# Splitting the first weight transfer and moving four turned tiles in a GLA/HGRN2 + SwiGLU step kernel

## The chip, the core and the metric

One core of one Trainium2 chip runs the whole step: one layer over 1024 new prompt tokens and 64 sample tokens (8 sequences of 8). The metric is device time in microseconds, the median of repeated executions. The core has five engines with queues of their own: PE (TensorE: matrix products and transposes; PEld is its weight load), ACT (ScalarE), DVE (VectorE), POOL (GpSimd) and SP (SyncE, which in this kernel only issues DMAs). Every wait between them is written out as a semaphore; an engine works through its own list strictly in order.

## The reference

```python
def trunk(x, s_gla, s_hgrn, norm_mix, w_in, ..., norm_ffn, w1, w3, w2, norm_final):
    m, sa, sb = mixer(rmsnorm(x, norm_mix[l]), ...)     # combined projection w_in, two gated linear mixers, w_o
    x = x + m
    x = x + swiglu(rmsnorm(x, norm_ffn[l]), w1[l], w3[l], w2[l])
    return rmsnorm(x, norm_final), ...                  # and the new states

def rmsnorm(x, g):
    y = xf * lax.rsqrt(jnp.mean(xf * xf, axis=-1, keepdims=True) + EPS) * g

def swiglu(h, w1, w3, w2):
    return (jax.nn.silu(h @ w1) * (h @ w3)) @ w2
```

All in float32, with D_MODEL = 1024 and a hidden width of 2816 in the feed-forward. Only the first projection and the start of the feed-forward are touched here.

## The kernel before

**Products in three parts.** Each float32 operand is split in two parts, hi (rounded to the matrix engine's format) and lo (the rest). A product is hi·hi + hi·lo + lo·hi, three matmuls (`three`, L1750 to L1752). For weights, ACT copies the raw unit to `whi` (`split_hi`, L698 and L699) and DVE subtracts to get `wlo` (`split_lo`, L1166 and L1169). A unit is 128 x 2048: for the first projection, eight blocks k of the model width, 256 columns each.

**Normalised and turned tiles.** A stage takes four 128-token tiles: ACT squares and sums (L726, L746), takes ln and exp for the inverse root (L704, L706), DVE scales (L1177, L1184), PE transposes block by block into PSUM (`first_turn` L1768, `turn` L1788, the 64 sample tokens L1792), ACT copies each turned block with the norm's gain to the hi part (`first_hi` L758, `turned_hi` L775, samples L779) and DVE makes the lo part (`first_lo` L1192, `turned_lo` L1203).

**The opening.** SP issues in this order: x tiles 0 and 1 (512 KB each), `con` (192 KB, identity among it), `raw0` = unit 0 (1 MB), `pv` (14 KB), x tiles 2 and 3, the sample x, `raw_one` = unit 1 (1 MB, into a part of `p_main`), then constants. ACT's list: squares of tiles 0 and 1; `split_hi(0)` in two halves once `raw0` is there; four `first_hi`, of two blocks each; squares of tiles 2 and 3; `split_hi(1)`. DVE: scale; `split_lo(0)`; four `first_lo`; scale of tiles 2 and 3; `split_lo(1)`. PE: sixteen transposes; then 48 matmuls (L1831) of unit 0 on the first 256 tokens, in three passes of 16: hi·hi, which waits for `hi_done` (the whole of `whi`) and per pair of blocks for `th_done`, then lo-weights, which wait for `lo_done`, then lo-activations, which wait for `tl_done`; then sixteen transposes of tiles 2 and 3, and unit 1, which waits for its `lo_done`.

**The feed-forward's start.** Eleven groups of 256 hidden columns; per group six steps (three token chunks by two column tiles) of `w1` and `w3` products, then the outputs. For group 0, the last normalising stage (stage 3: tokens 512 to 1023 and the samples) runs inside the first two steps, whose chunk (tokens 0 to 383) doesn't need it. PE's list is

```python
w1_step(0); w1_step(1); w3_step(0)
turn(3, 0..3)                    # banks 4 to 7
w3_step(1, 0, 3)                 # 3 of 8 blocks: 9 matmuls
turn(3, 4..8)                    # turn k waits for the lo part of turn k - 4; 8 is the samples
w3_step(1, 3)                    # 5 blocks: 15 matmuls
pe.wait_ge(tl_done, ...)         # all lo parts of stage 3
hidden(0, range(2, 6))
```

ACT's list there is: the four tiles' squares and inverse roots, `silu(0, 0)` (L1089, waits for `w3_step(0)`), nine `turned_hi`, then `split_w2`. DVE's: scale, `gate_step(0, 0)` (L1672, L1680, L1684: three instructions, after silu), nine `turned_lo`, then `wlo` of w2. ACT looks silu up in another table than ln and exp; the load (ACT_TABLE_LOAD) is not in the source, the compiler puts it in front of the instruction that needs it.

Of the kernel before, what the change touches and what calls it, by code (L numbers as in the profile page):

```python
# [8 lines left out]
ACT = mybir.ActivationFunctionType  # L9
# [4 lines left out]
KT_D = D // P  # L14
# [146 lines left out]
def build(nc, x_prompt, x_sample, state_gla, state_hgrn, wstream_a, wstream_l, wstream_b, wstream_f,  # L161
          consts, pvec, w_a2, norm_final,
          y_prompt, y_sample, new_gla_p, new_hgrn_p, new_gla_s, new_hgrn_s):
    with ExitStack() as ctx:
        def sem(name):
            return ctx.enter_context(nc.semaphore(name))
# [9 lines left out]
        raw0 = tensor(ctx, "raw0", [P, 2048])  # L176
# [120 lines left out]
        x0_ld = sem("x_loaded_tile0")  # L297
        x_ld = [sem("x_loaded_tile1"), sem("x_loaded_pair1"), sem("x_loaded_sample"), sem("x_loaded_half1")]
        half_done = sem("weights_hi_first_half")
        one_ld = sem("unit_1_loaded")  # L300
        paired = sem("low_rank_parts_paired")
        xr_ld = sem("x_reloaded")
        raw0_ld, raw1_ld = sem("raw0_loaded"), sem("raw1_loaded")
# [58 lines left out]
        def _(sp):  # L362
            def load_pair(p):
                for t in (2 * p, 2 * p + 1):
                    sp.dma_start(x_res[:, PLACE[t], :], x_prompt[t * P:(t + 1) * P, :]).then_inc(
                        x_ld[p] if t else x0_ld, 16)

            load_pair(0)
            sp.dma_start(con[:, 0:C_M32], consts[:, 0:C_M32]).then_inc(id_ld, 16)
            sp.dma_start(raw0[:], wstream_a[0]).then_inc(raw0_ld, 16)  # L370
            sp.dma_start(pv[:], pvec).then_inc(pv_ld, 16)
            load_pair(1)
            sp.dma_start(x_res[0:NS, 8, :], x_sample).then_inc(x_ld[2], 16)
            sp.dma_start(raw_one, wstream_a[1]).then_inc(one_ld, 16)
# [307 lines left out]
        def _(act):  # L682
            act.preload_act_table_set("natural_log_exp_and_others")

            def split_hi(u):

                size = L_SIZE if u % HALF_UNITS == L_UNIT else 2048
                if u == 1:
                    act.wait_ge(one_ld, 16)
                else:  # L690
                    act.wait_ge(raw0_ld, 16 * max(u, 1))
                if u >= 2:
                    act.wait_ge(used, u - 1)
                s = slot_of(u)
                first = 0
                if u in IN_HALVES:
                    first = 1024
                    nc.scalar.activation(whi[s][:, 0:first], raw_of(u)[:, 0:first], ACT.Copy).then_inc(half_done, 1)  # L698
                nc.scalar.activation(whi[s][:, first:size], raw_of(u)[:, first:size], ACT.Copy).then_inc(hi_done, 1)  # L699
# [8 lines left out]
            def squares(n):  # L708

                main, samp = stage_parts(n)[:2]  # L710
                if n == 1:
                    act.wait_ge(x_ld[3], 16 * 4)
                    act.wait_ge(used, O0_UNIT)
                if n == 2:
                    act.wait_ge(on_dve, 4 * NSC)
                if n == 3:
                    act.wait_ge(ev_v, F0_UNIT + 2)
                    fold(raw1[0:NS, D:2 * D])
                cnt = tiles_before(n)
                for m, (place, rows, x, scratch) in enumerate(main):  # L720
                    if n == 1:

                        scratch = wide(junk[:])
                        if m:
                            act.wait_ge(sq_done, cnt + m)
                    nc.scalar.activation(scratch, x, ACT.Square,  # L726
                                         accum_out=ms[0:rows, place:place + 1]).then_inc(sq_done, 1)
                for m, (place, num, rows) in enumerate(row_groups(n)):
                    if m:

                        act.wait_ge(fold_dve, 1)
                        nc.scalar.activation(samp[3], samp[2], ACT.Square,
                                             accum_out=ms[0:rows, place:place + 1]).then_inc(sq_done, 1)
                    act.wait_ge(sq_done, cnt + 4 + m)
                    inverse_root(ms[0:rows, place:place + num], rs[0:rows, place:place + num],
                                 lnms_done, groups_before(n) + m + 1, rs_done)
# [138 lines left out]
            for h in range(2):  # L875
# [20 lines left out]
                if h == 0:  # L896

                    act.wait_ge(eps_set, 1)
                    first_squares(0)
                    split_hi(0)  # L900
                    act.wait_ge(pv_ld, 16)
                    for kk in range(4):
                        first_hi(0, kk)
                    first_squares(1)
                    split_hi(1)
                    first_squares(2)
                    for kk in range(4):
                        first_hi(1, kk)
                    turned_hi(0, KT_D)

                    act.wait_ge(lb_v, 1)
                    nc.scalar.activation(lbw[:, 0:2, :], lbw[:, 0:2, :], ACT.Exp).then_inc(lb_e, 1)
                    evacuate(0, 0)
                    split_hi(2)
                    evacuate(0, 1)
                else:
                    act.wait_ge(used, u0)
# [166 lines left out]
            def silu(i, st):  # L1084
                act.wait_ge(step_pe, i * 6 + (st + 1))

                act.wait_ge(gl_done, i * 6 + (st + 1))
                w = FF_CHUNKS[st // 2][1]
                nc.scalar.activation(gated[:, st % 2, 0:w], ps[:, 2 * (st % 2), 0:w], ACT.Silu).then_inc(silu_f, 1)  # L1089
# [21 lines left out]
            act.wait_ge(used, F0_UNIT)  # L1111
            nc.scalar.activation(whi[1][:], raw0[:], ACT.Copy).then_inc(hi_done, 1)
            squares(3)
            silu(0, 0)
            for k in range(KT_D + 1):
                turned_hi(3, k)
            split_w2(0)
            for st in range(1, 6):
# [38 lines left out]
        def _(dve):  # L1157
# [14 lines left out]
            def scale(n, group=0):  # L1172

                parts = [stage_parts(n)[0], [stage_parts(n)[1]]][group]
                dve.wait_ge(rs_done, groups_before(n) + group + 1)
                for place, rows, x, scratch in parts:
                    nc.vector.tensor_scalar(scratch, x, rs[0:rows, place:place + 1], None,  # L1177
                                            ALU.mult).then_inc(xn_done, 1)
# [551 lines left out]
            nc.vector.memset(x_res[NS:P, 8, :], 0.0)  # L1730
            scale(3)
            scale(3, 1)
            gate_step(0, 0)
            for k in range(KT_D + 1):
                turned_lo(3, k)
            lo_of(2, raw0, F0_UNIT + 3)
            for st in range(1, 6):
# [9 lines left out]
        def _(pe):  # L1747
# [49 lines left out]
            for h in range(2):  # L1797
# [18 lines left out]
                if h == 0:  # L1816
                    for kk in range(4):
                        first_turn(0, kk)

                    w_hi = whi[0][:].rearrange("p (k n) -> p k n", k=KT_D)  # L1820
                    w_lo = wlo[0][:].rearrange("p (k n) -> p k n", k=KT_D)
                    for m, (w, x) in enumerate(((w_hi, h_hi), (w_lo, h_hi), (w_hi, h_lo))):
                        if m == 0:
                            pe.wait_ge(hi_done, 1)
                        if m == 1:
                            pe.wait_ge(lo_done, 1)
                        for ft in range(2):
                            for k in range(KT_D):
                                if m != 1 and ft == 0 and k % 2 == 0:
                                    pe.wait_ge(tl_done if m else th_done, k // 2 + 1)  # L1830
                                nc.tensor.matmul(ps[:, 2 * ft, 0:256], w[:, k, ft * P:(ft + 1) * P], x[:, k, 0:256],  # L1831
                                                 start=(m == 0 and k == 0), stop=(m == 2 and k == KT_D - 1))
                    for kk in range(4):
                        first_turn(1, kk)
                    pe.wait_ge(lo_done, 2)
                    a_chunk(1, 0, False, (0,))
                    turn(0, KT_D)
                    a_chunk(1, 0, False, (1,))
                    pe.wait_ge(tl_done, turns_before(1))
                    a_chunk(0, 1, True)  # L1840
                    a_chunk(1, 1, True)
                else:
                    pe.wait_ge(tl_done, turns_before(2))
# [407 lines left out]
            def w3_step(st, first=0, end=KT_D):  # L2251
                ch, ft = divmod(st, 2)
                col, w = FF_CHUNKS[ch]
                a, b = slice(ft * P, (ft + 1) * P), slice(col, col + w)
                for k in range(first, end):
                    last = three(ps[:, 2 * (st % 2) + 1, 0:w], w3_hi[:, k, a], w3_lo[:, k, a],
                                 f_hi[:, k, b], f_lo[:, k, b], k == 0, k == KT_D - 1)
                if end == KT_D:
                    last.then_inc(step_pe, 1)
# [37 lines left out]
            w3_step(0)  # L2297
            for k in range(4):
                turn(3, k)
            w3_step(1, 0, 3)  # L2300
            for k in range(4, KT_D + 1):
                turn(3, k)
            w3_step(1, 3)
            pe.wait_ge(tl_done, turns_before(N_STAGES))
            hidden(0, range(2, 6))
            outputs(0)
# [87 lines left out]
```

## Time and profile before

| what | us |
|---|---|
| median of 3 runs | 1397.18 (1396.20 to 1397.42) |
| the profiled execution | 1396.33 |
| its span on the core | 1394.5 |
| PE busy, PEld busy | 1365.6, 1247.7 |
| DVE, ACT, POOL busy | 632.1, 380.9, 62.1 |
| clock granted to PE, mean | 0.993 |

The profiled execution took 1.83 us more than its span; that part lies around the program. It is 0.85 us under the median of the runs. In the views below a line of a timeline begins with the start and the length in us, then engine, source line, operation and tiles ("out<-in"), the count of instructions merged into it (xN), and in brackets how long the engine had been idle before it and what ended that.

### The profile page before, as it was taken

The page shows a single profiled execution, that of the slowest core. Times are in us where ns is not written, and L with a number is a line of the kernel's source. Part 1 is how long each engine was busy: PE and PEld are TensorE (multiplying, and loading weights), DVE is VectorE, ACT ScalarE, POOL GpSimd, SP SyncE. Part 2 cuts the span into 40 slices and gives each one's busy share as a digit, 9 for nine tenths or more (in the row PEclk, how much of TensorE's full clock was granted, in tenths as well). Part 3 has the DMA queues.
Part 4 walks back from the last instruction along what each step waited for, and adds up shares of the span by engine and source line. Part 5 has one row for each costly group of instructions (what it writes and reads, how often), then busy time and mean ns, then how long its engine had stood idle before and what let it go on. Part 6 is the DMA issues. An engine that isn't in the chain of part 4 may idle for free.

```text
span 1394.5 us, 20842 instructions
## 1 busy us (share of the span) xinstructions
PE 1365.6 (98%) x8932; PEld 1247.7 (89%) x8932; DVE 632.1 (45%) x953; ACT 380.9 (27%) x539; POOL 62.1 (4%) x105
## 2 busy tenths in 40 slices
PE   7999999998999999999999999999999999999997
PEld 6997899987878879999999999999999998989896
DVE  4324685663226665563333343424343424252527
ACT  5226355622244564351010101010102010111115
POOL 0010312000002210000000000000000000000000
PEclk9999999999999999999999999999999999999999
DMA  5622111343222113220101011010101010101003
GB/s 183 168 79 91 61 36 60 134 134 109 91 94 91 62 57 108 91 107 31 43 29 42 37 32 58 30 60 31 60 30 60 30 60 30 60 30 60 30 1 128
DMA packets 28471, 95.14 MB, mean 68 GB/s; under 512 B 2272, under 2 KB 15872, under 8 KB 19584
## 3 DMA queue, kind: packets, MB, share of 16 engines
q1 hardware_dynamic: 28416, 94.33, 19.3%
q8 instruction: 43, 0.70, 0.2%
q14 instruction: 12, 0.10, 0.0%
HBM read 86.07 MB, written 8.00 MB: 67 GB/s over the span
## 4 chain that ended last, share of the span: by engine, by line
PE 93%; DVE 3%; DMA 2%; ACT 1%; SPq 0%; issue 0%; DVEq 0%; ACTq 0%
PE ps L1750 28%; PE ps L1752 28%; PE ps L1751 28%; PE ps L1757 1%; PE ps L1758 1%; PE ps L2081 1%; PE ps L2077 1%; PE ps L1962 1%; PE ps L2064 1%; DMA x_res<-in_x_prompt 1%; DVE wlo L1169 1%; PE ps L2054 1%; DMA raw<-in_wstream_a 1%; PE ps L1788 1%; PE ps L2042 1%; PE ps L1831 1%
## 5 line engine op out<-in xcount | busy, mean ns | idle before, releaser
L1750 PE MATMUL ps<-f_hi,whi 128*128 128x384 f32 (+1 forms) x1056 | 347.9, 329 | 0.7 <-DVE f_lo L1203 0.7
L1751 PE MATMUL ps<-f_lo,whi 128*128 128x384 f32 (+1 forms) x1056 | 347.7, 329 | 0.0
L1752 PE MATMUL ps<-f_hi,wlo 128*128 128x384 f32 (+1 forms) x1056 | 347.6, 329 | 0.0
L1672 DVE TENSOR_TENSOR gated<-gated,ps 128x384 f32<-128x384 f32 (+1 forms) x66 | 35.1, 533 | 400.1 <-ACT gated L1089 400.1
L1089 ACT ACTIVATE gated<-ps 128x384 f32<-128x384 f32 (+1 forms) x66 | 31.3, 475 | 664.5 <-PE ps L1752 664.5
L1750 PEld LDWEIGHTS ps<-f_hi,whi 128*128 128x128 f32 x1056 | 198.4, 188 | 1.5 <-DVE f_lo L1203 1.0
L1751 PEld LDWEIGHTS ps<-f_lo,whi 128*128 128x128 f32 x1056 | 198.4, 188 | 0.5
L1752 PEld LDWEIGHTS ps<-f_hi,wlo 128*128 128x128 f32 x1056 | 198.4, 188 | 0.0
L1703 DVE TENSOR_TENSOR x_res<-ps,x_res 128x512 f32<-128x512 f32 x198 | 132.6, 688 | 63.8 <-PE ps L1752 63.8
L1750 PE MATMUL ps<-h_hi,whi 128*128 128x320 f32 (+2 forms) x464 | 155.6, 335 | 0.5 <-DVE h_lo L1203 0.5
L1752 PE MATMUL ps<-h_hi,wlo 128*128 128x320 f32 (+2 forms) x464 | 153.3, 330 | 0.0
L1751 PE MATMUL ps<-h_lo,whi 128*128 128x320 f32 (+2 forms) x464 | 153.2, 330 | 0.0
L1751 PE MATMUL ps<-wlo,g_hi 128*128 128x512 f32 x352 | 137.2, 390 | 0.0
L1750 PE MATMUL ps<-whi,g_hi 128*128 128x512 f32 x352 | 137.1, 390 | 0.0
L1752 PE MATMUL ps<-whi,g_lo 128*128 128x512 f32 x352 | 137.0, 389 | 0.0
L1750 PEld LDWEIGHTS ps<-h_hi,whi 128*128 128x128 f32 x464 | 87.3, 188 | 8.2 <-DVE h_lo L1203 0.7
L1752 PEld LDWEIGHTS ps<-h_hi,wlo 128*128 128x128 f32 x464 | 87.4, 188 | 7.3
L1751 PEld LDWEIGHTS ps<-h_lo,whi 128*128 128x128 f32 x464 | 87.5, 188 | 6.9
L1169 DVE TENSOR_TENSOR wlo<-raw,whi 128x2048 fp32r<-128x2048 f32 (+1 forms) x28 | 60.9, 2175 | 42.9 <-ACT whi L699 42.8
L1750 PE MATMUL ps<-whi,pr_main 128*128 128x256 f32 x256 | 75.8, 296 | 3.4 <-DVE x_res L1599 2.1
L1752 PEld LDWEIGHTS ps<-whi,g_lo 128*128 128x128 f32 x352 | 66.1, 188 | 13.9
L1750 PEld LDWEIGHTS ps<-whi,g_hi 128*128 128x128 f32 x352 | 66.1, 188 | 13.5
(277 smaller groups left out, 1842.4 us busy)
## 6 DMA issues: line engine op xcount, KB each, us to landing
raw<-in_wstream_f SPq DMA_DIRECT2D x33, 1024.0 KB, 4.8
raw<-in_wstream_a SPq DMA_DIRECT2D x19, 1024.0 KB, 4.8
raw<-in_wstream_b SPq DMA_DIRECT2D x16, 1024.0 KB, 4.8
x_res<-in_x_prompt SPq DMA_DIRECT2D x12, 512.0 KB, 5.0
out_y_prompt<-x_res SPq DMA_DIRECT2D x7, 512.0 KB, 2.6
x_res<-in_state_hgrn SPq DMA_DIRECT2D x4, 512.0 KB, 8.6
val<-in_x_prompt SPq DMA_DIRECT2D x4, 512.0 KB, 8.0
out_new_hgrn_s<-x_res SPq DMA_DIRECT2D x4, 512.0 KB, 5.0
```

What stands on the lines that cost most here:

```text
L1089: nc.scalar.activation(gated[:, st % 2, 0:w], ps[:, 2 * (st % 2), 0:w], ACT.Silu).then_inc(silu_f, 1)
L1169: nc.vector.tensor_tensor(wlo[s][:, first:size], raw_of(u)[:, first:size], whi[s][:, first:size].bitcast(F32), ALU.subtract).then_inc(lo_d ...
L1672: nc.vector.tensor_tensor(gated[:, s, 0:w], gated[:, s, 0:w], ps[:, 2 * s + 1, 0:w], ALU.mult).then_inc(gm_done, 1)
L1703: nc.vector.tensor_tensor(x, ps[:, 4 + m % 4, :], x, ALU.add).then_inc(y_dve, 1)
L1750: nc.tensor.matmul(out, a_hi, b_hi, start=first, stop=False)
L1751: nc.tensor.matmul(out, a_hi, b_lo, start=False, stop=False)
L1752: return nc.tensor.matmul(out, a_lo, b_hi, start=False, stop=last)
L1757: nc.tensor.matmul(out, a, b_hi, start=first, stop=False)
L1758: return nc.tensor.matmul(out, a, b_lo, start=False, stop=last)
L1788: last = nc.tensor.transpose(ps[:, bank, j * P:(j + 1) * P], scratch[:, k // 4, (k % 4) * P:(k % 4 + 1) * P], ident)
L1831: nc.tensor.matmul(ps[:, 2 * ft, 0:256], w[:, k, ft * P:(ft + 1) * P], x[:, k, 0:256], start=(m == 0 and k == 0), stop=(m == 2 and k == KT ...
L1962: nc.tensor.matmul(ps[:, g, :].rearrange("p (n t) -> p n t", n=4), ones, sum_place(C, g), start=True, stop=True).then_inc(ss_pe, 1)
```

## The change

Three things. SP: `pv` goes ahead of unit 0, unit 0 is loaded as two transfers of 512 KB (columns 0 to 1023, then the rest), each with a semaphore, and SP waits for the first of them before it issues x tiles 2 and 3 and all that follows. ACT and PE: unit 0 is split and used half by half: the first half's copy, two `first_hi`, the second half's copy, the other two; PE's first pass waits for the first half at block 0 and for the second at block 4. Feed-forward: four `turned_hi` go ahead of `silu(0, 0)`, four `turned_lo` ahead of `gate_step(0, 0)`, and five blocks (15 matmuls) of `w3_step(1)` instead of three (9) stand between the turns 0 to 3 and the turns 4 to 8.

```diff
-        one_ld = sem("unit_1_loaded")
+        one_ld, part_ld = sem("unit_1_loaded"), sem("unit_0_first_half_loaded")
@@ SP
             load_pair(0)
             sp.dma_start(con[:, 0:C_M32], consts[:, 0:C_M32]).then_inc(id_ld, 16)
-            sp.dma_start(raw0[:], wstream_a[0]).then_inc(raw0_ld, 16)
             sp.dma_start(pv[:], pvec).then_inc(pv_ld, 16)
+            sp.dma_start(raw0[:, 0:1024], wstream_a[0][:, 0:1024]).then_inc(part_ld, 16)
+            sp.dma_start(raw0[:, 1024:2048], wstream_a[0][:, 1024:2048]).then_inc(raw0_ld, 16)
+
+            sp.wait_ge(part_ld, 16)
             load_pair(1)
@@ ACT, opening
                     first_squares(0)
-                    split_hi(0)
+                    act.wait_ge(part_ld, 16)
+                    nc.scalar.activation(whi[0][:, 0:1024], raw0[:, 0:1024], ACT.Copy).then_inc(half_done, 1)
                     act.wait_ge(pv_ld, 16)
-                    for kk in range(4):
+                    for kk in range(2):
+                        first_hi(0, kk)
+                    act.wait_ge(raw0_ld, 16)
+                    nc.scalar.activation(whi[0][:, 1024:2048], raw0[:, 1024:2048], ACT.Copy).then_inc(hi_done, 1)
+                    for kk in range(2, 4):
                         first_hi(0, kk)
@@ ACT, feed-forward
             squares(3)
+            for k in range(4):
+                turned_hi(3, k)
             silu(0, 0)
-            for k in range(KT_D + 1):
+            for k in range(4, KT_D + 1):
                 turned_hi(3, k)
@@ DVE, feed-forward
             scale(3, 1)
+            for k in range(4):
+                turned_lo(3, k)
             gate_step(0, 0)
-            for k in range(KT_D + 1):
+            for k in range(4, KT_D + 1):
                 turned_lo(3, k)
@@ PE, opening
-                        if m == 0:
-                            pe.wait_ge(hi_done, 1)
...
+                                if m == 0 and ft == 0 and k == 0:
+                                    pe.wait_ge(half_done, 1)
+                                if m == 0 and ft == 0 and k == KT_D // 2:
+                                    pe.wait_ge(hi_done, 1)
@@ PE, feed-forward
             for k in range(4):
                 turn(3, k)
-            w3_step(1, 0, 3)
+            w3_step(1, 0, 5)
             for k in range(4, KT_D + 1):
                 turn(3, k)
-            w3_step(1, 3)
+            w3_step(1, 5)
```

## Rows read from the trace of the kernel before

**Rows 1.** The page's chain that ended last: its shares by engine.
```profile
PE 93%; DVE 3%; DMA 2%; ACT 1%; SPq 0%; issue 0%; DVEq 0%; ACTq 0%
```

**Rows 2.** Timeline, feed-forward's start, 603 to 616 us: PE.
```profile
605.75 1.91 PE L1788 MATMUL ps<-con,f_xn 128*128 128x128 f32 x16
607.41 0.42 PE L1750 MATMUL ps<-f_hi,whi 128*128 128x384 f32 x1
...
609.06 2.30 PE L1788 MATMUL ps<-con,f_xn 128*128 128x128 f32 x16
611.46 0.68 PE L1792 MATMUL ps<-con,raw 64*128 64x64 f32 x8
612.07 0.45 PE L1750 MATMUL ps<-f_hi,whi 128*128 128x384 f32 x1
...
615.64 0.44 PE L1750 MATMUL ps<-f_hi,whi 128*128 128x384 f32 x1 [0.69 <-DVE f_lo L1203]
```

**Rows 3.** Timeline, the same stretch: ACT.
```profile
603.01 1.28 ACT L1089 ACT_TABLE_LOAD   x1
605.95 0.49 ACT L1089 ACTIVATE gated<-ps 128x384 f32<-128x384 f32 x1 [1.66 <-PE ps L1752]
606.39 2.42 ACT L775 ACTIVATE f_hi<-ps,pv 128x512 fp32r<-128x512 f32 x4
609.70 2.42 ACT L775 ACTIVATE f_hi<-ps,pv 128x512 fp32r<-128x512 f32 x4 [0.89 <-PE ps L1788]
612.18 1.75 ACT L779 ACTIVATE f_hi<-ps,pv 128x64 fp32r<-128x64 f32 x8
```

**Rows 4.** Timeline, the same stretch: DVE.
```profile
606.47 0.56 DVE L1672 TENSOR_TENSOR gated<-gated,ps 128x384 f32<-128x384 f32 x1 [1.66 <-ACT gated L1089]
...
607.93 5.36 DVE L1203 SCALAR_TENSOR_TENSOR f_lo<-ps,pv,f_hi 128x512 fp32r<-128x512 f32 x8
613.96 1.63 DVE L1203 SCALAR_TENSOR_TENSOR f_lo<-ps,pv,f_hi 128x64 fp32r<-128x64 f32 x8 [0.68 <-ACT f_hi L779]
```

**Rows 5.** Timeline, ACT around another table load, at 104 us.
```profile
104.21 1.92 ACT L699 ACTIVATE whi<-raw 128x2048 fp32r<-128x2048 f32 x1 [5.66 <-DMA raw<-in_wstream_b]
106.14 1.28 ACT L953 ACT_TABLE_LOAD   x1
```

**Rows 6.** Timeline, opening, 0 to 22 us: PE, ACT, DVE and SP's issues.
```profile
0.74 0.88 SPq L365 DMA_DIRECT2D x_res<-in_x_prompt  x2
...
4.68 0.61 SPq L374 DMA_DIRECT2D p_main<-in_wstream_a  x1
...
9.05 3.65 PE L1768 MATMUL ps<-con,val 128*128 128x128 f32 x16 [9.05 <-DVE val L1184]
9.62 1.06 ACT L698 ACTIVATE whi<-raw 128x1024 fp32r<-128x1024 f32 x1 [2.16 <-DMA raw<-in_wstream_a]
...
11.53 3.01 ACT L758 ACTIVATE h_hi<-ps,pv 128x256 fp32r<-128x256 f32 x8
...
12.98 3.22 DVE L1192 SCALAR_TENSOR_TENSOR h_lo<-ps,pv,h_hi 128x256 fp32r<-128x256 f32 x8
...
17.09 1.91 ACT L699 ACTIVATE whi<-p_main 128x2048 fp32r<-128x2048 f32 x1
...
21.37 0.39 PE L1750 MATMUL ps<-h_hi,whi 128*128 128x256 f32 x1
```

**Rows 7.** Chain of waits in the opening: start, length, the transfer it waited for.
```profile
1.21 4.51 DMA x_res<-in_x_prompt
```

**Rows 8.** View of the tile p_main, 0 to 25 us: unit 1's transfer, issue to landing.
```profile
DMA to landing us min/median/max: 12.3/12.3/12.3
```

**Rows 9.** Stretches around two idle times of PE: length, busy us of PE, PEld, DVE, ACT, POOL, granted clock, DMA share, GB/s.
```profile
300.00:304.00 4.00, 1.86 (x31) 1.62 (x24) 2.91 (x9) 2.00 (x2) 0.00 (x0) 1.00 0.87 266
326.00:330.00 4.00, 3.12 (x15) 3.12 (x16) 2.24 (x4) 1.20 (x2) 0.00 (x0) 0.50 0.69 231
```

**Rows 10.** Timeline, PE: the first transposes after the second of those idle times.
```profile
326.88 1.11 PE L1788 MATMUL ps<-con,val 128*128 128x128 f32 x4 [5.99 <-DVE h_lo L1203]
```

## Prediction

> **What bounds the kernel now.** I read the page's chain of waits first: PE carries 93% of it [rows 1], so an edit moves the end only by what it adds to or takes from PE's idle time. PE's own waits came second. At the feed-forward's start there are two stretches of lost time. The turns 4 to 7 and the samples' turn take from 609.06 until the next product at 612.07 [rows 2]. Unhindered they would take less: the turns 0 to 3, the same sixteen transposes, have the next product 1.66 us behind them (605.75 to 607.41), and the samples' eight take 0.61 (611.46 to 612.07), so 2.27. The lost part is 3.01 - 2.27 = 0.74 us. The second is in front of 615.64, where PE waits for the last lo part. Products here come every (609.06 - 607.41) / 9 = 0.18 us, a little less without the first; fifteen from 612.07 take 2.72 (the first 0.29, then 0.174 each), so PE could go on at 614.79 and loses 0.85. Together 1.59 us. In the opening PE has no break that a single row shows; ACT does, 2.16 us in front of 9.62, for `raw0` [rows 6].
>
> Those are the amounts that could be won: of 1394.5 us, 0.1% in one place and a few tenths of a microsecond in the other.
>
> **Feed-forward, step by step.** ACT before: silu at 605.95, then hi of turns 0 to 3 from 606.39, 2.42 us for four [rows 3]. Turn 0 ends too late for silu to have cost anything: turn 4 begins on PE at 609.06 and its hi at 609.70, 0.64 later, after an idle stretch; turn 0 began at 605.75, and 605.75 + 0.64 = 606.39. So hi 0 to 3 stays where it is, 606.39 to 608.81. DVE gains: lo 0 starts near 607.08 instead of 607.93 [rows 4] and lo 3 ends near 609.8, at 0.67 us each (5.36 / 8).
>
> PE now puts 15 products in place of 9 between the turns, six more at 0.174: turn 4 begins at 609.06 + 1.04 = 610.10, and its hi cannot start before 610.74.
>
> ACT has from 608.81 to 610.74 for silu. What comes with it is the table load, which before ran at 603.01 under idle time. That it stays directly in front of the silu instruction and isn't drawn ahead of the copies is shown by the load at 106.14, which follows a copy at once [rows 5]; that it doesn't wait for what silu waits for is shown by its start at 603.01, 2.9 us ahead of silu. So: load 608.82 to 610.10, silu to 610.60. It just fits, ACT is free for hi 4 at 610.74, hi 4 to 7 end at 613.16.
>
> DVE: `gate_step` begins when silu ends, 610.63, and took 606.47 to 607.93 = 1.46, so lo 4 starts at 612.09 where before it started at 607.93 + 4 x 0.67 = 610.61. That is 1.48 us later. The samples' turn waits for lo 4 (four banks) and moves from 611.46 to 612.94. PE reaches it at 610.10 + 1.66 = 611.76 and stands 1.18. Behind that turn everything is a chain with no slack: hi of the samples 0.72 later (612.18 - 611.46), 613.66 to 615.41; lo 615.44 to 617.07; PE at 617.12 against 615.64. The nine products left over cover only until 615.2. PE's idle time becomes 1.18 + 1.9 = 3.07 in place of 1.59: **+1.48 us**. Bounds: with the table load off this path (silu at 608.81, lo 4 at 611.4) the chain is turn 4 + 0.64, four hi 2.42, the samples' hi 1.75, lo 1.64 and a start of 0.05: 616.6, still +0.98, because the six products were moved from behind the turns, where they covered that chain, to the front. Above, +1.6, if load and silu come 0.1 late. I take 1.48, for the load has rows of its own. PE's list of waits has none behind this place, so nothing is caught up there and, with PE's share of the chain [rows 1], all of it reaches the end.
>
> **Opening.** The path: sixteen transposes from 9.05, ending 12.70, four per step, so steps end near 10.1, 11.0, 11.8 and 12.7. ACT could only copy `raw0` from 9.62, in two halves until 11.6, and then eight hi copies, 11.53 to 14.54, 0.36 from start to start [rows 6]. In the changed order: first half copied by 9.2; hi of step 1 from 10.15, of step 2 from 11.03, free 11.74; second half, 0.95 to the next start; hi of steps 3 and 4 from 12.69, free 14.12. That is 0.26 us ahead of 14.38. DVE's lo of the first blocks is the loser: the second half's lo can't start before 12.8, where before the first lo copy started at 12.98, so the eight lo copies end at 17.15 instead of 16.20. PE's third pass, which reads them, comes at 17.5, so this is hidden; without that cover it would cost up to 0.95.
>
> What ends the opening is unit 1: ACT copies it at 17.09, DVE's subtraction ends, and PE begins at 21.37. 0.26 of gain goes through only if unit 1 is there at 16.83. Before, it was issued at 4.68 and landed 12.3 us later, 16.98 [rows 6, 8], just ahead of its use. Now its issue waits for the first half. x tile 1 landed at 1.21 + 4.51 = 5.72 [rows 7] and `raw0` at 9.62; the first half's last byte is 0.735 of the 1.26 MB between, so 5.72 + 0.58 x 3.9 = 8.0. SP issues x tile 2 at 8.05 and comes to unit 1 some 1.6 us later. The first issue of the kernel at 0.74 to `raw0`'s landing at 9.62 moved 2.31 MB in 8.9 us from empty queues; tiles 2 and 3, the sample and unit 1 are 2.36 MB, so unit 1 lands at 17.0. ACT's use: 17.05 instead of 17.09. Tiles 2 and 3 by the same measure at 13.0, ahead of their use at 14.1. **-0.05 us**, between -0.26 (unit 1 in time) and +0.9 (unit 1 at 18.0, a microsecond late). `pv` ahead of unit 0 costs its issue, 0.45 us, inside the 2.16 that ACT waits. The constants behind unit 1 and unit 2's load (now about 0.9 later, with the first subtraction) have no reader before 28 us.
>
> By the Trainium skill, DMA: Bandwidth & Descriptors, section Queues, rings and completion order, each DMA engine takes descriptors of one queue in the order of issue; the tiles behind `raw0` then take little from it, and holding them back buys nothing but an empty stretch. The trace agrees as far as it goes (0.52 MB per tile, landing 5.72 and 9.62 in order). Were the rule wrong, the first half would land nearer 7, unit 1 at 16, and the opening would give the whole -0.26.
>
> **Sum.** The profiled execution: 1396.33 (span 1394.5 and 1.83 around it). +1.48 - 0.05 = +1.43: 1397.8. It lay 0.85 under the median, so the forecast is 1397.18 + 1.43 = 1398.6, +0.10%. About 0.2%, 2.8 us, is what a measurement of this kernel can tell from no change, so this is a forecast of no change that can be measured, with the sign to slower.
>
> **Rivals.**
> - Unit 1 lands late. For it: it is now issued 5 us later, and its landing had 0.1 us to spare. Against: it has only tiles and the sample ahead of it. At 18.0: +1.48 + 0.9, 1399.6. To pass 2.8 us it would have to land at 18.4. Chance 0.10.
> - The table load isn't where I put it: +0.98 - 0.05, 1398.1. For it: the compiler places it. Against: rows 5. Chance 0.07.
> - The edit gains what stands idle, 1.59, and 0.26 in the opening: 1395.3. It needs the samples' hi and lo (3.4 us with their gaps) behind the turn to fit under nine products (1.7 us), which the rows exclude unless the samples' turn comes earlier than before. Chance 0.04.
> - Slower by more than can be overlooked: PE stands so long, 1.18 and then 1.9 us within 5.4, that its granted clock falls to half at the new start of step 2. After a wait of 5.99 us the clock was 0.50 over 326 to 330, 1.2 GHz of 2.4 [rows 9, 10]; five microseconds of work at half speed cost 2.5, giving 1401.1. Against: the stretch 300 to 304 holds 2.14 us of idle PE and shows 1.00 [rows 9], and each new wait is shorter than that. It decides only if the waits act like the 5.99. Chance 0.05. The Trainium skill, TensorE: Matmul & The Clock Gate, section Part 1: The HAM clock gate, says that the array falls back to half rate when idle; the 0.50 agrees, and taken for any gap it would give the 1401.1.
>
> **How the numbers follow.** The forecast's own case (opening -0.26 to +0.3, feed-forward 1.4 to 1.6: 1398.3 to 1399.1) has 0.70, the rivals 0.26, the unnamed 0.04. Runs of the kernel before differ by 1.2 us, so I widen each end by 0.6 or more and take in the table-load case and most of the late unit: 1397.1 to 1400.0. Slower by over 0.2% (above 1399.97): the clock 0.05, a part of the late unit 0.03, unnamed 0.01: 0.09. Faster by over 0.2% (below 1394.4): no case reaches it; 0.02 for the unnamed. Same 0.89.
>
> **What would show it.** Feed-forward: an ACT_TABLE_LOAD between the fourth and fifth hi copy; the samples' turn waiting about 1.2 us; step 2 about 1.9 us idle, put down to lo. It is wrong if these waits are under 1.6 together. Opening: ACT's first copy near 8 to 8.5, ending the 2.16 wait early; x tile 2's issue near 8; unit 1's copy between 16.8 and 17.3; PE's first product of unit 1 at 21.1 to 21.5, against 21.37. A landing of unit 1 past 17.1 shows the hold-back costing; a granted clock under 1.00 behind 617 shows the last rival.

## Result and the profile after

The changed kernel takes 1399.48 us (median of 12 runs, 1397.01 to 1402.13) against 1397.30 for the kernel before in the same series (12 runs, 1394.81 to 1398.53). The ratio is 1.0018 with a 95% interval of 1.0010 to 1.0026, so +2.5 us, between +1.4 and +3.6. It is slower, for the interval excludes no change; its middle lies just under the 0.2% that the prediction took for the least that can be told from no change. The forecast was +1.4 us.

**Feed-forward's start, after.** Timeline of the changed kernel, PE, ACT and DVE in turn, 603 to 617 us:

```profile
604.88 1.91 PE L1800 MATMUL ps<-con,f_xn 128*128 128x128 f32 x16
606.55 0.42 PE L1762 MATMUL ps<-f_hi,whi 128*128 128x384 f32 x1
...
609.24 1.91 PE L1800 MATMUL ps<-con,f_xn 128*128 128x128 f32 x16
612.13 0.68 PE L1804 MATMUL ps<-con,raw 64*128 64x64 f32 x8 [0.99 <-DVE f_lo L1213]
612.74 0.44 PE L1762 MATMUL ps<-f_hi,whi 128*128 128x384 f32 x1
616.32 0.44 PE L1762 MATMUL ps<-f_hi,whi 128*128 128x384 f32 x1 [1.72 <-DVE f_lo L1213]
```

```profile
605.52 2.42 ACT L778 ACTIVATE f_hi<-ps,pv 128x512 fp32r<-128x512 f32 x4 [3.39 <-PE ps L1800]
607.97 1.28 ACT L1097 ACT_TABLE_LOAD   x1
609.26 0.49 ACT L1097 ACTIVATE gated<-ps 128x384 f32<-128x384 f32 x1
609.88 2.42 ACT L778 ACTIVATE f_hi<-ps,pv 128x512 fp32r<-128x512 f32 x4
612.85 1.75 ACT L782 ACTIVATE f_hi<-ps,pv 128x64 fp32r<-128x64 f32 x8 [0.55 <-PE ps L1804]
```

```profile
606.24 2.73 DVE L1213 SCALAR_TENSOR_TENSOR f_lo<-ps,pv,f_hi 128x512 fp32r<-128x512 f32 x4 [2.29 <-ACT f_hi L778]
609.78 0.56 DVE L1682 TENSOR_TENSOR gated<-gated,ps 128x384 f32<-128x384 f32 x1 [0.81 <-ACT gated L1097]
...
611.24 2.72 DVE L1213 SCALAR_TENSOR_TENSOR f_lo<-ps,pv,f_hi 128x512 fp32r<-128x512 f32 x4
614.64 1.63 DVE L1213 SCALAR_TENSOR_TENSOR f_lo<-ps,pv,f_hi 128x64 fp32r<-128x64 f32 x8 [0.67 <-ACT f_hi L782]
```

Read it from turn 0, since the two kernels reach it at different times: step 2 begins 616.32 - 604.88 = 11.44 us after turn 0, before it was 615.64 - 605.75 = 9.89 [rows 2]. That is +1.55. The table load, which stood at 603.01 under ACT's idle time [rows 3], now stands between the fourth and the fifth hi copy; DVE waits for silu (0.81), its gate step runs where lo 4 could have run, and PE waits twice.

**Opening, after.** Timeline, all engines, 0 to 22 us:

```profile
8.07 0.80 SPq L365 DMA_DIRECT2D x_res<-in_x_prompt  x2
8.07 1.06 ACT L904 ACTIVATE whi<-raw 128x1024 fp32r<-128x1024 f32 x1 [0.55 <-DMA raw<-in_wstream_a]
...
9.56 0.57 SPq L377 DMA_DIRECT2D p_main<-in_wstream_a  x1
...
14.20 1.09 ACT L749 ACTIVATE val<-x_res 128x1024 f32<-128x1024 f32 x1
...
17.50 1.92 ACT L702 ACTIVATE whi<-p_main 128x2048 fp32r<-128x2048 f32 x1 [0.52 <-DMA p_main<-in_wstream_a]
...
21.81 0.39 PE L1762 MATMUL ps<-h_hi,whi 128*128 128x256 f32 x1 [0.41 <-DVE wlo L1179]
```

ACT gets the first half at 8.07 in place of 9.62 [rows 6] and is 0.18 us ahead when it turns to tiles 2 and 3 (14.20 against 14.38). Then it waits 0.52 us for unit 1, and PE's first product of unit 1 comes at 21.81 against 21.37: +0.44. The two local sums make 1.99 us, inside the measured interval.

The profiled execution as a whole shows only 1395.2 against 1394.5, +0.7. From unit 1's first product to turn 0 it took 604.88 - 21.81 = 583.07 us, before 605.75 - 21.37 = 584.38: 1.3 less in a stretch that the change doesn't touch. The last section shows where the granted clock differs there; it is the reason to read the parts from their own stretches.

### The profile page after: what moved, and what is told of

The parts are those of the page before. It is cut to its first block, busy times and chain, and to the rows that moved or that the text cites. A ratio compares the mean times of both kernels' runs of the same rounds, so it can differ in the third digit from the quotient of the medians.

```text
span 1395.2 us, 20844 instructions
## 1 busy us (share of the span) xinstructions
PE 1363.7 (98%) x8932; PEld 1246.3 (89%) x8932; DVE 632.2 (45%) x953; ACT 381.3 (27%) x539; POOL 62.1 (4%) x105
## 4 chain that ended last, share of the span: by engine, by line
PE 92%; DVE 3%; DMA 2%; ACT 1%; SPq 1%; issue 0%; DVEq 0%; ACTq 0%
PE ps L1762 28%; PE ps L1764 28%; PE ps L1763 28%; DMA raw<-in_wstream_a 1%; PE ps L1769 1%; PE ps L1770 1%; PE ps L2095 1%; PE ps L2091 1%; PE ps L1976 1%; PE ps L2078 1%; DVE wlo L1179 1%; DMA p_main<-in_wstream_a 1%; PE ps L2068 1%; PE ps L2056 1%; DMA x_res<-in_x_prompt 0%; ACT whi L702 0%
```

## Experiments

Totals are ratios to the kernel before on the same chip. "Step 2" is its distance from turn 0; "unit 1" is issue plus time to landing (given to 0.1 us by the trace), then PE's first product of unit 1. e1 to e8 ran on one chip, e9 to e11 on a second, e12 on a third. The three columns in us are from one profiled execution each. Where no ratio stands, the kernel was run once, and its total is not used. A blank under "step 2" is the feed-forward as before, not read.

| run | step 2 | unit 1 landed | first product | ratio, 95% |
|---|---|---|---|---|
| before | 9.89 | 16.98 | 21.37 | |
| after | 11.44 | 17.49 | 21.81 | 1.0018 (1.0010 to 1.0026) |
| e1_opening_only | 9.88 | 18.95 | 23.27 | 1.0004 (0.9995 to 1.0013) |
| e2_ff_only | 11.42 | 17.28 | 21.60 | 1.0012 (1.0003 to 1.0021) |
| e3_no_hold | 11.41 | 18.04 | 22.39 | 1.0024 (1.0015 to 1.0033) |
| e4_three_blocks | 11.43 | 18.22 | 22.52 | 1.0029 (1.0020 to 1.0038) |
| e5_preload | 10.78 | 17.97 | 22.27 | one run |
| e6_preload_three_nohold | 10.51 | 18.36 | 22.69 | one run |
| e7_late_wait | 9.04 | 16.87 | 21.19 | 0.9995 (0.9986 to 1.0004) |
| e8_late_wait_halves | 9.04 | 15.43 | 21.09 | 0.9992 (0.9983 to 1.0000) |
| e9_split_only | | 17.2 | 21.50 | one run |
| e10_pv_first | | 16.5 | 21.00 | one run |
| e11_hold_unit1_first | 11.43 | 17.03 | 21.38 | one run |
| e12_split_and_pv | | 17.67 | 23.26 | one run |

**The two parts alone.** e1 takes the changed kernel and puts back the feed-forward; e2 the other way round.

```diff
# e1: against the changed kernel
-            for k in range(4):
-                turned_hi(3, k)
             silu(0, 0)
-            for k in range(4, KT_D + 1):
+            for k in range(KT_D + 1):
                 turned_hi(3, k)
...
-            w3_step(1, 0, 5)
+            w3_step(1, 0, 3)
```

e1, expected: 

> Only the opening's part of the change, the feed-forward as before. My theory (the held-back queue makes unit 1 land late): unit 1 lands near 17.5 us, PE's first product of unit 1 starts near 21.8 (21.37 before, 21.81 after), and at the feed-forward the stretch from turn 0 to step 2 is 9.9 us as before; in all +0.4 us on the kernel before. Rival (the opening's shift changes what the clock does around 300 to 334 us, and that is the larger part of the measured +2.2): +1 us or more with this part alone.

e2, expected: 

> Only the feed-forward's part, the opening as before. My theory: from turn 0 to step 2 it takes 11.4 us in place of 9.89, the samples' turn waiting 1.0 and step 2 waiting 1.7, first product of unit 1 at 21.4; in all +1.5 us. Rival (the two parts share the loss evenly, or the clock falls behind the new waits): +1.0, or over +3 with a granted clock under 1.00 behind step 2's start.

The feed-forward's part gives +1.53 in its stretch (606.78 to 618.20) and +1.7 us in all, so it carries its own loss. PE's wait in the kernel with this part alone, first the samples' turn, then step 2:

```profile
614.02 0.68 PE L1796 MATMUL ps<-con,raw 64*128 64x64 f32 x8 [0.98 <-DVE f_lo L1205]
618.20 0.44 PE L1754 MATMUL ps<-f_hi,whi 128*128 128x384 f32 x1 [1.72 <-DVE f_lo L1205]
```

The opening alone was worse in its profile than I expected: the first half landed only at 9.07, unit 1 at 18.95, and PE waited 1.79 us for unit 1's lo part:

```profile
18.97 1.92 ACT L702 ACTIVATE whi<-p_main 128x2048 fp32r<-128x2048 f32 x1 [1.86 <-DMA p_main<-in_wstream_a]
...
23.27 0.38 PE L1758 MATMUL ps<-h_hi,whi 128*128 128x256 f32 x1 [1.79 <-DVE wlo L1177]
```

Its total is +0.6 us, between -0.7 and +1.8. The 1.9 of the profile lies just above that: the landing of unit 1 differs between executions (17.49 to 18.95 in the four profiles with this list of transfers), so a single one can't be set against the median of eleven. The total shows no loss clear of noise from the opening alone, and doesn't exclude the rival's +1.

**What in the feed-forward costs it.** e4: three blocks again between the turns.

```diff
-            w3_step(1, 0, 5)
+            w3_step(1, 0, 3)
...
-            w3_step(1, 5)
+            w3_step(1, 3)
```

Expected: 

> The changed kernel with three blocks (9 products) between the turns as before, ACT's and DVE's order as changed. My theory (silu with its table load sets when lo 4 can start, whatever stands between the turns): from turn 0 to step 2 still 11.3 to 11.5 us, the samples' turn waits about 2.0 instead of 1.0 and step 2 about 0.7 instead of 1.7; total as the changed kernel. Rival (the six products moved to the front are the cost): 10.4 us, and 1.0 less in all.

```profile
605.30 1.91 PE L1800 MATMUL ps<-con,f_xn 128*128 128x128 f32 x16
608.61 1.91 PE L1800 MATMUL ps<-con,f_xn 128*128 128x128 f32 x16
612.54 0.68 PE L1804 MATMUL ps<-con,raw 64*128 64x64 f32 x8 [2.02 <-DVE f_lo L1213]
616.73 0.44 PE L1762 MATMUL ps<-f_hi,whi 128*128 128x384 f32 x1 [0.69 <-DVE f_lo L1213]
```

11.43 us, the wait only changes its place (2.02 and 0.69 for 0.99 and 1.72): PE's products don't matter as long as silu comes late. The rival, 10.4 us, is excluded. Its total is even higher than the changed kernel's; the intervals overlap.

e5 and e6 load silu's table early, e6 with three blocks and without SP's wait:

```diff
             squares(3)
+            act.preload_act_table_set("silu_and_others")
             for k in range(4):
                 turned_hi(3, k)
```

e5, expected: 

> The changed kernel with silu's table loaded right after the squares of stage 3, ahead of the turned tiles, where ACT waits for PE anyway. My theory (the load on the path costs 1.29 us of ACT, of which the part past hi 4's arrival counts, and the six products moved to the front hold the rest): from turn 0 to step 2 10.8 to 11.0 us, against 11.44 changed and 9.89 before. Rival (the order of silu alone, not its load, sets lo 4): 11.4. The opening is the changed one: unit 1 lands between 17.5 and 19.

e6, expected: 

> The same early load, with three blocks between the turns as before, and the opening without SP's wait. My theory: with the load gone the place of the six products does count, 10.4 to 10.6 us from turn 0 to step 2, 0.4 less than with five blocks; DVE's gate step ahead of lo 4 holds what is left over 9.89. Rival (products never count): 10.9 again. Opening: unit 1 lands at 17.2 to 18.1 if the two half transfers themselves cost, as in the first run without the wait, and at 16.9 to 17.3 if that run was a stray one.

ACT and DVE in e5:

```profile
604.70 1.28 ACT L1122 ACT_TABLE_LOAD   x1
608.08 2.42 ACT L778 ACTIVATE f_hi<-ps,pv 128x512 fp32r<-128x512 f32 x4 [2.10 <-PE ps L1801]
610.37 0.50 ACT L1097 ACTIVATE gated<-ps 128x384 f32<-128x384 f32 x1
```

```profile
611.43 0.55 DVE L1683 TENSOR_TENSOR gated<-gated,ps 128x384 f32<-128x384 f32 x1
613.15 2.73 DVE L1214 SCALAR_TENSOR_TENSOR f_lo<-ps,pv,f_hi 128x512 fp32r<-128x512 f32 x4 [0.18 <-ACT f_hi L778]
```

The load is under idle time again, the gate step follows lo 3 at once, and lo 4 now waits 0.18 for ACT's hi 4, which the later turn 4 holds back. Step 2 at 10.78 (just under the 10.8 to 11.0 expected): the load on the path was 0.66 of the 1.55. With three blocks, 10.51: the six products are 0.27 once the load is away. What is left is 0.62, and e6's rows put it on DVE's order, its turn 0 being at 605.79:

```profile
609.74 2.42 ACT L777 ACTIVATE f_hi<-ps,pv 128x512 fp32r<-128x512 f32 x4 [0.51 <-PE ps L1800]
609.79 0.55 DVE L1682 TENSOR_TENSOR gated<-gated,ps 128x384 f32<-128x384 f32 x1
...
611.24 2.72 DVE L1213 SCALAR_TENSOR_TENSOR f_lo<-ps,pv,f_hi 128x512 fp32r<-128x512 f32 x4
```

hi 4 begins at 609.74, but DVE runs the gate step until 611.24, and lo 4 starts 5.45 us after turn 0, where before it was 607.93 + 4 x 0.67 - 605.75 = 4.86 [rows 4]. The gate step stands between lo 3 and lo 4 and not ahead of lo 0, where ACT had nothing ready for DVE anyway. No run moves the gate step alone.

**The chain behind the samples' turn.** e7 is the kernel before with one edit:

```diff
-            pe.wait_ge(tl_done, turns_before(N_STAGES))
-            hidden(0, range(2, 6))
+            pe.wait_ge(tl_done, turns_before(N_STAGES) - 1)
+            hidden(0, range(2, 4))
+            pe.wait_ge(tl_done, turns_before(N_STAGES))
+            hidden(0, range(4, 6))
```

Expected: 

> The kernel before, with one edit at the feed-forward: steps 2 and 3 (tokens 384 to 767) no longer wait for the samples' lo part, only step 4 does. My theory (the samples' hi and lo behind the samples' turn are the chain that makes step 2 late): step 2 starts 9.0 to 9.1 us after turn 0 in place of 9.89, with no wait in front of it, and no new wait at step 4; in all -0.85 us. Rival (the wait moves to the next thing that is late): still 9.5 or more, or a wait of the same size later.

```profile
606.04 1.91 PE L1788 MATMUL ps<-con,f_xn 128*128 128x128 f32 x16
...
611.75 0.68 PE L1792 MATMUL ps<-con,raw 64*128 64x64 f32 x8
```

```profile
614.90 0.34 PE L1752 MATMUL ps<-f_hi,wlo 128*128 128x384 f32 x1
615.08 0.34 PE L1750 MATMUL ps<-f_hi,whi 128*128 128x384 f32 x1
615.25 0.34 PE L1751 MATMUL ps<-f_lo,whi 128*128 128x384 f32 x1
```

No break: the products go on every 0.17 us, and the one at 615.08, the sixteenth behind the samples' turn, is step 2's first. 9.04 us, 0.85 less than before, and PE's waits show none from there to the end. In all -0.7 us, between -2.0 and +0.6: the stretch shows the gain, the total can't.

**Unit 1 in the opening.** e3 takes SP's wait out of the changed kernel.

```diff
-            sp.wait_ge(part_ld, 16)
             load_pair(1)
```

Expected: 

> The changed kernel without SP's wait for the first half; the two transfers and the use half by half stay. My theory (ring order: what is queued behind doesn't slow what is ahead, so the hold-back only opens an empty stretch): the first half still lands near 8.0, within 0.4; unit 1 lands near 17.1 instead of 17.5, first product of unit 1 at 21.1 to 21.4; in all 0.4 to 0.6 less than the changed kernel, +1.5 on the kernel before. Rival (the hold-back speeds the first half): the first half lands at 8.7 or later, and unit 1 no earlier.

A miss. The first half came at 8.94 and unit 1 at 18.04, as the rival has it; e6, with the same opening, has 9.18 and 18.36, later than either of its own cases. But the first half came anywhere between 8.07 and 9.08 with the hold-back, and at 8.43 in e8 below without it, so a gain from holding back, if there is one, is lost in that spread. The hold-back alone isn't what makes unit 1 late, as I had it.

e8 puts unit 1 ahead of the sample, without hold-back, on top of e7's edit and the feed-forward as before:

```diff
-            sp.dma_start(x_res[0:NS, 8, :], x_sample).then_inc(x_ld[2], 16)
             sp.dma_start(raw_one, wstream_a[1]).then_inc(one_ld, 16)
+            sp.dma_start(x_res[0:NS, 8, :], x_sample).then_inc(x_ld[2], 16)
```

Expected: 

> The same late wait, with the halves of unit 0 but no hold-back, and unit 1 issued ahead of the sample x. My theory: unit 1 has 0.26 MB less ahead of it and lands 0.6 to 0.7 earlier than with the sample ahead, 16.3 to 17.4; PE's first product of unit 1 at 21.1 to 21.7; in all -0.6 to -1.1 us on the kernel before. Rival (the sample isn't what makes the transfers slow around 12 to 14 us): unit 1 at 18, first product at 22.4, and the total near the kernel before.

Unit 1 at 4.53 + 10.9 = 15.43, a microsecond earlier than the early end of what I expected, and PE's first product at 21.09 with no wait. That is 0.28 us ahead of the kernel before, but the old opening itself has 21.19 (e7) to 21.60 (e2) on the same chip, so a gain in PE's start isn't shown. What moves with the sample is the stretch in which the transfers run at half rate. e8 and e3 have the same list of transfers but for the sample's place. Stretches of e8, columns as in [rows 9], the last three being the granted clock, the DMA share and GB/s:

```profile
12.00:14.00 2.00, 1.38 (x10) 1.15 (x8) 1.17 (x2) 2.00 (x5) 0.00 (x0) 1.00 1.04 405
14.00:16.00 2.00, 1.83 (x16) 1.69 (x15) 2.00 (x7) 2.00 (x4) 0.00 (x0) 1.00 1.03 189
```

of e3:

```profile
12.00:14.00 2.00, 1.41 (x10) 1.24 (x8) 1.04 (x1) 2.00 (x5) 0.00 (x0) 1.00 1.10 186
14.00:16.00 2.00, 1.84 (x15) 1.63 (x15) 2.00 (x6) 2.00 (x5) 0.00 (x0) 1.00 0.90 301
```

and of the kernel before:

```profile
12.00:14.00 2.00, 2.00 (x9) 1.45 (x7) 2.00 (x4) 2.00 (x6) 0.00 (x0) 1.00 1.06 205
14.00:16.00 2.00, 1.98 (x14) 1.77 (x15) 2.00 (x6) 2.00 (x5) 0.00 (x0) 1.00 0.95 386
```

In all 0.9992 (0.9983 to 1.0000), -1.1 us on the kernel before. It beats the changed kernel (1.0010 to 1.0026); against the kernel before its interval just reaches no change.

e9 to e12 asked what makes unit 1 late without the hold-back. e9 splits unit 0's transfer and nothing else, e10 moves `pv` and nothing else, e12 does both and leaves ACT, DVE and PE as before (it waits for both halves). e11 is the changed kernel with unit 1 ahead of the sample.

```diff
# e9, against the kernel before
-            sp.dma_start(raw0[:], wstream_a[0]).then_inc(raw0_ld, 16)
+            sp.dma_start(raw0[:, 0:1024], wstream_a[0][:, 0:1024]).then_inc(part_ld, 16)
+            sp.dma_start(raw0[:, 1024:2048], wstream_a[0][:, 1024:2048]).then_inc(raw0_ld, 16)
# e10, against the kernel before (e12: both)
-            sp.dma_start(raw0[:], wstream_a[0]).then_inc(raw0_ld, 16)
             sp.dma_start(pv[:], pvec).then_inc(pv_ld, 16)
+            sp.dma_start(raw0[:], wstream_a[0]).then_inc(raw0_ld, 16)
```

e9, expected: 

> The kernel before with one edit: unit 0 is loaded in two transfers of 512 KB; nothing is held back, pv keeps its place, and ACT waits for both halves. Open: why unit 1 lands at 18.0 to 18.4 without the hold-back, where the kernel before has it at 16.9 to 17.3. Theory A (rows of 4 KB in place of 8 KB for unit 0, and one issue more, make the transfers ahead of unit 1 slower): unit 1 at 17.8 to 18.4. Theory B (the place of pv does it, its rows of 112 bytes now standing ahead of unit 0): 16.9 to 17.4 here.

e10, expected: 

> The kernel before with one edit: pv is issued ahead of unit 0, which stays one transfer. Theory A (the two transfers of unit 0 cost): unit 1 at 16.9 to 17.4. Theory B (pv's place costs): 17.8 to 18.4.

e11, expected: 

> The changed kernel with unit 1 issued ahead of the sample x, the hold-back kept. Theory (the transfers run at about half rate around the sample's, and unit 1 behind it pays for that; the hold-back costs its empty stretch besides): unit 1 lands 1.5 to 2.5 earlier than the changed kernel's 17.5 to 19.0, at 15.8 to 17.0, later than the 15.4 of the same order without hold-back; PE's first product of unit 1 at 21.1 to 21.2, limited by ACT and DVE. Rival (the empty stretch is what makes unit 1 late): still 17.5 or more. From turn 0 to step 2 11.4.

e12, expected: 

> The kernel before with SP's list as in the run without hold-back (pv ahead, unit 0 in two transfers), but ACT, DVE and PE as before: unit 0 is copied in one go once both halves are there. Neither edit alone made unit 1 late (17.2 with the two transfers, 16.5 with pv ahead). Theory C (the two together do, in the transfers themselves): unit 1 at 17.8 to 18.4. Theory D (the use by halves does: what ACT and DVE read and write in SBUF while the transfers run): 16.5 to 17.4.

Neither edit alone makes unit 1 late (17.2, and 16.5, earlier than either theory had it), which speaks against A and B; both together give 17.67, between C and D. The rates lean to C: with both edits, no hold-back and the sample ahead (e3, e6, e12) the transfers move 284 to 324 GB/s in 6 to 8 us and 301 to 307 in 14 to 16, where the kernel before, e2, e7, e9 and e10 have 348 to 381 and 348 to 402, and e12 uses unit 0 as the kernel before does. Why the two together are slower stays open. e11 gives 17.03, just past the range, and its first product comes at 21.38, later than expected; held back it is 1.6 us later than e8's 15.43 (on another chip), and its 8 to 10 us stretch moves 129 GB/s against e8's 410. With the sample out of the way, then, the hold-back's empty stretch seems to show, in one run of each; with the sample ahead, kernels with and without it can't be told apart (17.49 to 18.95, and 18.04, 18.36 and e12's 17.67).

## Why the prediction was right, and where its sizes were off

- **Feed-forward, +1.48; measured +1.55** (e2 alone +1.53). Step by step: hi 0 starts 0.64 after turn 0 as forecast (605.52); the load begins where hi 3 ends; by the starts the samples' turn loses 612.13 - 609.24 - 1.66 = 1.23 (1.18 forecast) and step 2 616.32 - 612.74 - 1.68 = 1.90 (1.9).
- **The lower bound, +0.98 without the load on the path**: e5 has +0.89. Its reason was only half right: I put all of it down to the six products. Taken back (e6), they return 0.27; by e6's rows the other 0.62 is DVE's gate step ahead of lo 4.
- **Opening, -0.05; measured +0.44** in the changed kernel, and with the same opening, on one chip, first products at 23.27, 22.52 and 22.27 against 21.60 and 21.19 in the old one. The mis-sized term is unit 1's landing, 17.0. The first half came nearly as forecast here (8.07 for 8.0, but 8.4 to 9.1 in e1, e4, e5 and e11); from tile 2's issue to unit 1's landing it took 9.4 to 9.9 us and not 8.9. I had taken 8.9 from the kernel's first train, which has no 64-row sample in it. The rate dips at the sample in every run; against a usual 385 GB/s I estimate from stretches of 1 us that 0.2 to 0.65 MB less goes through between 11 and 18 us, 0.3 in the changed kernel, which would be enough for the missed 0.5 us. No run takes the sample out, so that it is the whole of it is not shown. ACT's forecast gain of 0.26 (0.18 measured) needed unit 1 at 16.83.
- **The rival "unit 1 lands late"** is what happened, half a microsecond late where it was priced at one, and its price per microsecond was right: 17.50 - 17.09 = 0.41 against 0.44 measured. I gave it 0.10, too little, for before its landing had 0.1 us to spare and the change adds five microseconds to its issue.
- **The hold-back buys little**: it left 180 GB/s in 8 to 10 us where the kernel before has 361, and the first half is hardly earlier with it (8.07 to 9.08, without it 8.43 to 9.18). That agrees, as far as this spread can tell, with the Trainium skill's rule of ring order (DMA: Bandwidth & Descriptors, section Queues, rings and completion order). Some tenths are not excluded: in 6 to 8 us the five kernels with the hold-back move 339 to 384 GB/s, the four with the same two transfers and `pv` ahead but no hold-back 284 to 331. The stretch 8 to 10 us of the changed kernel, then of the kernel before:

```profile
8.00:10.00 2.00, 0.88 (x5) 0.91 (x6) 1.81 (x3) 1.06 (x1) 0.00 (x0) 1.00 0.70 180
```

```profile
8.00:10.00 2.00, 0.94 (x5) 0.98 (x6) 0.91 (x2) 0.38 (x1) 0.00 (x0) 1.00 0.94 361
```

- **The clock rival** fell: 612 to 618 and 618 to 624 show 1.00 in the changed kernel. The row held against it, 1.00 after 2.14 us of idle PE in 300 to 304, was of one execution and weaker than it looked: behind that same wait the clock falls in seven of the fourteen profiles, 300 to 320 showing 0.91 in the changed kernel and 0.83 in e3. That the argument came out right is in part luck.
- **Sum:** +1.43 forecast; 1.99 by the local stretches, 1.4 to 3.6 measured. 1399.48 lies in the range (1397.1 to 1400.0), but above the forecast's own case (1398.3 to 1399.1), and the opening's +0.44 above that case's -0.26 to +0.3. The range held because its ends were widened for the spread of runs. The call of no change that can be measured rested on 0.2% as the least that can be told, and twelve runs of each told 0.18%.

## What to carry to other kernels

An instruction moved behind others on ScalarE takes its table load with it: look where the load stood, what hid it there, and whether the engine is as idle at the new place. Work that covers a chain must stay behind the chain's start; ask first who really needs the chain's last piece (here one wait put two steps later was worth 0.85 us in its stretch, more than any shuffle in front of it). When a transfer lands just in time, size its landing from a train with the same pieces, and move a small awkward transfer behind the large one that is needed first.

## What the runs showed of the hardware

The granted clock between 260 and 340 us differs from run to run of nearly the same program. It falls to 0.50 (1.2 GHz) for some microseconds at up to three places. In all fourteen profiles it falls with PE's wait of 5.3 to 6.0 us near 321 to 327, and in seven of them behind PE's wait of about 2 us near 300. All fourteen also show it under 1.00 in 260 to 280, where PE is busy throughout: in the kernel before it falls close to 274, PE's last wait (1.0 us) having ended at 251.87. What brings it down there, or only sometimes near 300, was not tried. 320 to 340, the kernel before, the changed one, and 300 to 320 of e3:

```profile
320.00:340.00 20.00, 14.01 (x69) 12.32 (x69) 8.67 (x10) 6.19 (x6) 0.00 (x0) 0.83 0.26 93
```

```profile
320.00:340.00 20.00, 14.49 (x76) 12.60 (x75) 8.67 (x10) 6.19 (x6) 0.00 (x0) 0.91 0.30 107
```

```profile
300.00:320.00 20.00, 18.17 (x177) 17.31 (x176) 12.73 (x30) 5.13 (x6) 0.00 (x0) 0.83 0.48 134
```

The stretch from unit 1's first product to turn 0 took 582.7 to 587.6 us over the fourteen profiles, and the changed kernel's runs follow their mean clock: at 0.995 they take 1397.0 and 1397.3, at 0.991 1400.6 to 1402.1. This is larger than anything the change does.

In e12 PE was late without waiting: its products in the opening stay at the half-rate spacing (0.21 us at 256 columns) until 18 us, where the kernel before is at 0.12 from 14.6 on, and the first product of unit 1 comes at 23.26, though the granted clock is recorded as 1.00 there. 14 to 16 us of e12, with 9 products started where the kernel before has 14 (above):

```profile
14.00:16.00 2.00, 2.00 (x9) 1.55 (x9) 2.00 (x6) 2.00 (x6) 0.00 (x0) 1.00 0.91 307
```

In that stretch the spacing of the products tells the rate and the recorded clock doesn't.

Around the sample's transfer, which goes to 64 partitions, all transfers together run at about half rate: 205 GB/s in 12 to 14 us before and 186 in e3, 189 in 14 to 16 in e8 and 207 in 16 to 18 in e11, where the sample was put later. In the changed kernel and in e4 and e5 the dip is shallower (238, 291 and 283 GB/s in its lowest microsecond). That the sample's place sets it is shown by e3 against e8; by what means was not tried.
